# Low parts of sixteen weight units made by DVE instead of POOL, and complex tables doubled in four operations

**Profiler page.** One profiled execution on the slowest core, in us unless ns is written; L12 is line 12 of the kernel. 1 busy time (PEld: TensorE's weight loads), 2 busy tenths in 40 slices (PEclk: granted clock), 3 DMA queues, 4 the chain that ended last, 5 costly groups with the idle time before them and its releaser, 6 DMA issues.

```text
span 1733.7 us, 15205 instructions
## 1 busy us (share of the span) xinstructions
PE 1510.5 (87%) x4600; PEld 752.8 (43%) x4600; DVE 1195.1 (69%) x2625; ACT 731.2 (42%) x1879; POOL 676.0 (39%) x576
## 2 busy tenths in 40 slices
PE   7997999999988888888979898888888787889776
PEld 6886877675433333333424333333333232324222
DVE  8996665535877766676666676766666676666665
ACT  4331654201345444444544444444444454444443
POOL 5611412001644344434444444444444443444440
PEclk9998999999999999999999999999999999999999
DMA  6423421363999999999999999999999999999994
GB/s 222 112 59 79 122 85 49 146 267 113 420 422 421 421 421 421 422 421 422 422 421 422 421 421 421 422 421 422 420 421 420 422 416 423 415 421 407 422 421 201
DMA packets 92643, 591.23 MB, mean 341 GB/s; under 512 B 13696, under 2 KB 13824, under 8 KB 25728
## 3 DMA queue, kind: packets, MB, share of 16 engines
q0 software_dynamic: 75088, 541.10, 75.8%
q1 hardware_dynamic: 17184, 48.05, 8.1%
q10 hardware_dynamic: 288, 1.11, 0.2%
HBM read 584.85 MB, written 4.19 MB: 340 GB/s over the span
## 4 chain that ended last, share of the span: by engine, by line
DMA 42%; PE 35%; DVE 15%; ACT 5%; issue 2%; POOL 0%; SPq 0%; DVEq 0%; POOLq 0%
DMA arena<-in_peer_uv,idxU 41%; PE PS L979 16%; DVE arena L1042 8%; PE PS L945 5%; PE PS L724 4%; DVE arena L1458 4%; PE PS L920 3%; PE PS L908 2%; PE PS L851 1%; ACT arena L666 1%; PE PS L812 1%; ACT arena L660 1%; ACT L658 1%; ACT L651 1%; PE PS L831 1%
## 5 line engine op out<-in xcount | busy, mean ns | idle before, releaser
L979 PE MATMUL PS<-arena 128*128 128x512 f32 x2016 | 975.5, 618 | 189.9 <-ACT arena L666 188.0
L1458 DVE CUSTOM_DVE_ANT_0 arena<-arena 128x1024 f32<-128x1024 f32 x512 | 626.2, 1224 | 388.2 <-DMA arena<-in_peer_uv,idxU 388.1
L474 POOL DMA_INDIRECT arena<-in_peer_uv,idxU x512 | 569.0, 1111 | 831.0 <-PE PS L979 670.7
L979 PEld LDWEIGHTS PS<-arena 128*128 128x128 f32 x2016 | 362.3, 193 | 768.6 <-ACT arena L666 441.2
L658 ACT ACTIVATE arena<-acts 128x1 f32<-128x1 f32 x512 | 103.6, 202 | 664.5 <-DVE acts L1458 663.5
L1042 DVE TENSOR_TENSOR arena<-arena 128x256 f32<-128x256 f32 (+6 forms) x232 | 204.9, 897 | 35.5 <-ACT arena L596 30.3
L666 ACT ACTIVATE arena<-sq,arena 128x128 f32<-128x128 f32 x504 | 202.3, 401 | 16.5
L660 ACT ACTIVATE arena<-arena,gates 128x1 f32<-128x1 f32 x512 | 150.8, 295 | 16.6
L439 POOL TENSOR_TENSOR w_lo<-w_in_s,w_hi 128x1024 fp32r<-128x1024 f32 x33 | 84.1, 2550 | 163.0 <-ACT w_hi L549 162.9
L945 PE MATMUL PS<-arena 128*128 128x512 f32 x256 | 119.4, 593 | 0.4 <-DMA arena<-in_w_pq 0.4
L724 PE MATMUL PS<-x_hi,w_lo 128*128 128x512 f32 x256 | 104.0, 406 | 9.4 <-DVE x_lo L1042 8.8
(11 more groups left out here) (191 smaller groups left out, 1080.2 us busy)
## 6 DMA issues: line engine op xcount, KB each, us to landing
w_in_s<-in_w_units SPq DMA_DIRECT2D x36, 512.0 KB, 3.6
arena<-in_w_pq SPq DMA_DIRECT2D x8, 1024.0 KB, 16.8
arena<-in_peer_uv,idxU POOLq DMA_INDIRECT x512, 20.0
arena<-in_w_o SPq DMA_DIRECT2D x2, 2048.0 KB, 15.0
arena<-in_xT SPq DMA_DIRECT2D x4, 512.0 KB, 6.3
arena<-in_w_pa SPq DMA_DIRECT2D x1, 2048.0 KB, 8.2
arena<-in_w_pb SPq DMA_DIRECT2D x1, 2048.0 KB, 7.6
arena<-in_x SPq DMA_DIRECT2D x4, 512.0 KB, 5.3
```

The lines of the kernel that those rows point to most:

```text
L474: pool.indirect_dma_start(uv[b].rearrange("p a d -> p (a d)"), None, peer_uv, bass.IndirectOffsetOnAxis(idxU[n % 2][:, k:k + 1], 0)).then_ ...
L979: last = pe.matmul(PS[:, 4 + 2 * (tile % 2) + e], diag[:, m % NDIAG], uv[row_buffer(m)][:, 1, 512 * e:512 * e + 512], start=head == 0 and ...
L1458: dve.tensor_tensor_reduce(uv[b][:, 0], uv[b][:, 0], x1[:, n // HEADS], 1.0, 0.0, ALU.mult, ALU.add, acts[n % 2][:, k:k + 1]).then_inc(u_d ...
```

**Timings so far.**

| what | value |
|---|---|
| median of 3 runs | 1735.58 us (1735.33 to 1737.67) |
| the profiled execution | 1735.49 us, span 1733.7 us |
| busy over the span: PE, DVE, ACT, POOL | 1510.5, 1195.1, 731.2, 676.0 us |
| chain that ended last: DMA, PE, DVE, ACT | 42%, 35%, 15%, 5% |
| 0 to 50 us: PE, DVE, POOL busy | 40.56, 42.73, 31.52 us |
| 105 to 148 us: PE, DVE, POOL busy; granted clock | 34.08, 41.56, 12.29 us; 0.91 |
| 148 to 200 us: PE, DVE, POOL busy; granted clock | 50.09, 34.50, 18.06 us; 0.95 |

**Task.**

```python
# D_MODEL = 1024, SEQ = 512, S5: 32 groups x 16 channels, 64 complex states each
proj = x @ w_in[l]                      # 512 x 1024 by 1024 x 4608
u_s5, q_h, f_h, i_h, g_h, gate_a, gate_b = jnp.split(proj, split_at, axis=-1)
# S5: a complex diagonal scan over time, per group
lam_bar = jnp.exp(lam * dt)
b_bar = ((lam_bar - 1.0) / lam)[..., None] * b_mat
bu = jnp.einsum('bsgh,gph->sbgp', uf, b_bar)
_, states = lax.associative_scan(combine, (a, bu), axis=0)
y = jnp.real(jnp.einsum('sbgp,ghp->bsgh', states, c_mat)) + d_skip * uf
y = jax.nn.gelu(y); y = y * jax.nn.sigmoid(y @ w_glu + b_glu)
# beside it the HGRN2 branch; both gated, projected, added to x, layer norm
# then PEER: per token 8 heads x 16 experts, rows of peer_u and peer_v gathered from HBM
act = jax.nn.gelu(jnp.einsum('thkd,td->thk', peer_u[e], xb))
out = jnp.einsum('thk,thkd->td', gates * act, peer_v[e])
```

**Modification.** For units 3 to 18 the subtraction that makes `w_lo` moves from POOL's program to DVE's, placed at fixed points of the S5 chain; it signals on a semaphore of its own (`w_low_by_dve`), on which PE waits for these units and for unit 0. Units 1, 2 and 19 to 35 stay with POOL. The input matrices get four buffers instead of two, so DVE no longer waits for PE's turns before it writes pieces 2 and 3. The complex multiplication of six chained operations (`cmul`) becomes `extend`: real and imaginary parts are multiplied together in two operations over twice the elements, then one subtraction and one addition; it is used in the three steps of the powers and the six doublings of the tables.

```diff
--- before.py
+++ after.py
@@ -71,6 +71,7 @@
 PI = 3.1415925
 
 RING = 4
+DVE_LOW = (3, 19)
 TURN_AT = 10
 TOE_AT = 19
 AHEAD = 3
@@ -146,13 +147,14 @@
         X, Xs, CX, CXs, BB, BBs = (part(48 + 2 * i, [G, GH]) for i in range(6))
         s5_mat = part(48, [4 * G * GH])
         small = part(60, [G * 32])
-        Wnat = [part(176 + 4 * i, [8, L, GH]) for i in range(2)]
+        Wnat = [part(kb, [8, L, GH]) for kb in (176, 180, 144, 148)]
         wsum = part(192, [8, L, GH])
         uT = part(184, [CH, L, NC])
         S = part(176, [G, NC])
-        Ec, Es = part(64, [G, NC]), part(72, [G, NC])
+        E = part(64, [2, G, NC])
+        Ec, Es = E[:, 0], E[:, 1]
         turned_sum = part(192, [G, NC])
-        etmp = part(192, [G, NC // 2])
+        etmp = part(192, [2, G, NC // 2])
         Yc = part(64, [G, NC])
         wglu = part(72, [CH, W2])
         yT = part(176, [CH, L, NC])
@@ -264,6 +266,7 @@
         next_w_high = sem("next_w_high")
         w_high_ready = sem("w_high_ready")
         w_low_ready = sem("w_low_ready")
+        w_low_by_dve = sem("w_low_by_dve")
         unit_computed = sem("unit_computed")
         unit_taken = sem("unit_taken")
         dve_step = sem("dve_step")
@@ -429,7 +432,7 @@
             for m in range(1, AHEAD):
                 pool.wait_ge(next_w_high, m)
                 pool.tensor_tensor(w_lo[:, m], w_in_s[:, m], w_hi[:, m], ALU.subtract).then_inc(w_low_ready, 1)
-            split = [AHEAD]
+            split = [DVE_LOW[1]]
 
             def split_low(upto):
 
@@ -447,13 +450,10 @@
             for q in range(CH):
                 pool.wait_ge(unit_taken, U_S5 + q + 1)
                 pool.dma_start(zU[q], uT[:, q]).then_inc(zu_stored, 16)
-                split_low(AHEAD + q + 1)
             pool.wait_ge(zu_stored, 16 * CH)
             pool.wait_ge(masks_ready, 1)
             for tau in range(L):
                 pool.dma_start(Uc[GH * tau:GH * tau + GH], by_step(zU, tau)).then_inc(chunks_loaded, 16)
-            split_low(U_G)
-
             split_low(AFTER_SCAN + AHEAD)
 
             pool.wait_ge(s5_taken, 4)
@@ -693,12 +693,19 @@
 
         @block.tensor
         def _(pe):
+            def wait_low(m):
+
+                if m == 0 or DVE_LOW[0] <= m < DVE_LOW[1]:
+                    pe.wait_ge(w_low_by_dve, m - AHEAD + 2 if m else 1)
+                else:
+                    pe.wait_ge(w_low_ready, m if m < AHEAD else AHEAD + m - DVE_LOW[1])
+
             def unit(m):
 
 
                 pair = U_V <= m < U_G
                 first = m - (m - U_V) % 2 if pair else m
-                pe.wait_ge(w_low_ready, first + 2 if pair else m + 1)
+                wait_low(first + 1 if pair else m)
                 if U_V + 2 <= m < U_G:
                     pe.wait_ge(states_taken, 4)
                 elif m >= 2:
@@ -732,7 +739,7 @@
                         pe.wait_ge(in_taken, q - 1)
                     for a in range(4):
                         last = pe.transpose(PS[:, 2 + q % 2, a * P:(a + 1) * P],
-                                            Wnat[q // 2 % 2][:, 4 * (q % 2) + a].rearrange("p l h -> p (l h)"), ident)
+                                            Wnat[q // 2][:, 4 * (q % 2) + a].rearrange("p l h -> p (l h)"), ident)
                     last.then_inc(in_turned, 1)
 
             for m in range(U_S5, TURN_AT):
@@ -1041,19 +1048,23 @@
             def tt(o, a, b, op):
                 return dve.tensor_tensor(o, a, b, op)
 
-            def cmul(outr, outi, ar, ai, br, bi, t):
-                chain(tt(t, ar, br, ALU.mult))
-                chain(tt(outr, ai, bi, ALU.mult))
-                chain(tt(outr, t, outr, ALU.subtract))
-                chain(tt(t, ar, bi, ALU.mult))
-                chain(tt(outi, ai, br, ALU.mult))
-                chain(tt(outi, t, outi, ALU.add))
-
+            def extend(z, to, frm, n, at, t):
+
+                new, old = z[:, :, :, to:to + n], z[:, :, :, frm:frm + n]
+                br, bi = (z[:, a, :, at:at + 1].unsqueeze(1).to_broadcast([P, 2, G, n]) for a in range(2))
+                tt(new, old, br, ALU.mult)
+                chain(tt(t, old, bi, ALU.mult))
+                tt(new[:, 0], new[:, 0], t[:, 1], ALU.subtract)
+                chain(tt(new[:, 1], new[:, 1], t[:, 0], ALU.add))
+
+            def split_low(m):
+                dve.wait_ge(w_high_ready, m - AHEAD + 1)
+                tt(w_lo[:, m % RING], w_in_s[:, m % RING], w_hi[:, m % RING], ALU.subtract).then_inc(w_low_by_dve, 1)
 
             dve.wait_ge(w_in_loaded[0], 16)
             dve.tensor_copy(w_hi[:, 0], w_in_s[:, 0]).then_inc(first_w_high, 1)
             dve.wait_ge(first_w_high, 1)
-            tt(w_lo[:, 0], w_in_s[:, 0], w_hi[:, 0], ALU.subtract).then_inc(w_low_ready, 1)
+            tt(w_lo[:, 0], w_in_s[:, 0], w_hi[:, 0], ALU.subtract).then_inc(w_low_by_dve, 1)
             for i in range(4):
                 dve.wait_ge(x_high_ready, i + 1)
                 tt(x_lo[i][:, :, :], xTs[:, 2 * i:2 * i + 2], x_hi[i][:, :, :], ALU.subtract).then_inc(x_low_ready, 1)
@@ -1104,6 +1115,7 @@
             tt(sm(5), sm(5), sm(3), ALU.mult)
             chain(tt(sm(6), sm(6), sm(3), ALU.mult))
             chain(dve.tensor_scalar(sm(6), sm(6), sgn, None, ALU.mult))
+            split_low(3)
 
             wr = sm(5).unsqueeze(2).to_broadcast([P, G, GH])
             wi = sm(6).unsqueeze(2).to_broadcast([P, G, GH])
@@ -1116,30 +1128,29 @@
             chain(tt(tmp, X, wi, ALU.mult))
             chain(tt(BBs, BBs, tmp, ALU.subtract))
             chain(dve.tensor_scalar(CX, CX, nsgn, None, ALU.mult))
+            split_low(4)
 
             for lo, n in ((1, 1), (2, 2), (4, 4)):
-                def power(a, k0, kn):
-                    return a[:, :, k0:k0 + kn]
-                t3 = Wnat[1].rearrange("p a l h -> p (a l h)")[:, 0:G * n].rearrange("p (g k) -> p g k", g=G)
-                br = prw[:, :, lo:lo + 1].to_broadcast([P, G, n])
-                bi = piw[:, :, lo:lo + 1].to_broadcast([P, G, n])
-                cmul(power(prw, lo + 1, n), power(piw, lo + 1, n), power(prw, 1, n), power(piw, 1, n), br, bi, t3)
+                t3 = Wnat[1].rearrange("p a l h -> p (a l h)")[:, 0:2 * G * n]
+                extend(pw, lo + 1, 1, n, lo, t3.rearrange("p (a g k) -> p a g k", a=2, g=G))
+                if n == 2:
+                    split_low(5)
 
             for k in range(L):
                 dve.tensor_copy(rpr[:, :, L - 1 - k], prw[:, :, k])
                 last = dve.tensor_scalar(rpi[:, :, L - 1 - k], piw[:, :, k], sgn, None, ALU.mult)
             chain(last)
+            split_low(6)
             for q in range(4):
                 gs = slice(8 * q, 8 * q + 8)
-                if q >= 2:
-                    dve.wait_ge(in_turned, 2 * (q - 1))
                 full = [P, 8, L, GH]
-                tt(Wnat[q % 2], BB[:, gs, :].unsqueeze(2).to_broadcast(full),
+                tt(Wnat[q], BB[:, gs, :].unsqueeze(2).to_broadcast(full),
                    rpr[:, gs].unsqueeze(3).to_broadcast(full), ALU.mult)
                 chain(tt(wsum, BBs[:, gs, :].unsqueeze(2).to_broadcast(full),
                          rpi[:, gs].unsqueeze(3).to_broadcast(full), ALU.mult))
-                chain(tt(Wnat[q % 2], Wnat[q % 2], wsum, ALU.add))
+                chain(tt(Wnat[q], Wnat[q], wsum, ALU.add))
                 dve.engine_nop().then_inc(in_matrices, 1)
+                split_low(7 + q)
 
             def squared(cr, ci, c, si):
                 tt(sm(6), c, c, ALU.mult)
@@ -1151,6 +1162,7 @@
             squared(sm(9), sm(8), sm(4), sm(5))
             squared(sm(4), sm(5), sm(9), sm(8))
 
+            split_low(11)
             for q in range(4):
                 gs = slice(8 * q, 8 * q + 8)
                 full = [P, 8, L + 1, GH]
@@ -1159,16 +1171,20 @@
                 chain(tt(wtmp, CXs[:, gs, :].unsqueeze(2).to_broadcast(full),
                          piw[:, gs].unsqueeze(3).to_broadcast(full), ALU.mult))
                 tt(Wout[:, gs], Wout[:, gs], wtmp, ALU.subtract).then_inc(out_matrices, 1)
+                if q < 2:
+                    split_low(12 + q)
+            split_low(14)
+            split_low(15)
 
             dve.wait_ge(chunk_states, 4)
             dve.tensor_copy(Ec[:, :, 0], sm(4))
             chain(dve.tensor_copy(Es[:, :, 0], sm(5)))
             for lv in range(DOUBLINGS):
                 n = 1 << lv
-                low, high = slice(0, n), slice(n, 2 * n)
-                cmul(Ec[:, :, high], Es[:, :, high], Ec[:, :, low], Es[:, :, low],
-                     Ec[:, :, n - 1:n].to_broadcast([P, G, n]), Es[:, :, n - 1:n].to_broadcast([P, G, n]),
-                     etmp[:, :, low])
+                extend(E, n, 0, n, n - 1, etmp[:, :, :, 0:n])
+                if lv == 4:
+                    split_low(16)
+            split_low(17)
 
             for j in range(4):
                 gs = slice(8 * j, 8 * j + 8)
@@ -1182,6 +1198,8 @@
                                                   ALU.mult, ALU.add)
```

(2 more changed lines are left out.)

**After the run.** Faster: a run takes 0.62% less time than it did.

The changed kernel took 1726.16 us (median of 5 runs, 1722.06 to 1728.18) beside 1735.54 us for the kernel before (1735.21 to 1737.67); the ratio is 0.9938, with a 95% interval of 0.9928 to 0.9949. That is 9.4 us less, against 11 us forecast. Its profiled execution took 1728.18 us, span 1726.4 us. A later series of 5 runs gave 1726.20 us; the kernel before took 1737.37 us beside it, a ratio of 0.9944 (0.9931 to 0.9958).

What follows compares the result with a forecast made beforehand. Between 130 and 157 us DVE's chain through S5 tables, doublings and scans was taken to bound the kernel. PE's gain of 12 us, minus 1.4 for late low parts, gave about 11 us: 1724.5 us, range 1721 to 1730.

Steps and rivals of the forecast that it cites:

- GpSimd's subtractions hold VectorE: In doublings and scans: a DVE operation that meets a POOL subtraction is held about 2.2 us; three holds in doublings, 6.6 us.
- What VectorE gains ahead of the chunk states is lost: Before the doublings: DVE must wait for PE's chunk states, done at 100.3 us, so only 0.8 us of earlier start remains.
- The sum for the last scan: End of DVE's S5 chain: holds removed and shorter doublings, less added low parts, bring it about 10 us sooner, at 137.5 us.
- The four-operation doublings: In the table doublings: 36 operations become 24 with the same elements, about 2.3 us less.
- Two more holds go from the scans, 4.3 us: In DVE's scans after the doublings: two further holds by POOL subtractions disappear, saving 4.3 us.
- What TensorE gains at the scans: At L785: 8.7 us of waits, 1 to 2 us of half clock, next unit 5.54 instead of 7.26; 12 us in all.
- Late low parts of units 3 and 4: Behind long pieces of DVE's chain: these low parts reach PE late by about 0.7 us each, minus 1.4 us.
- What follows is released by TensorE and moves along: After the scans and the unit behind them: later work shifts earlier with PE, keeping about 11 us.

**Why the prediction was nearly right, and where its steps missed.**

**The main cause.** TensorE (PE in the rows) no longer waits for VectorE (DVE) at the scans of the S5 branch. These waits were 8.7 us in three pieces; they are gone, the four matmul pairs and the unit behind them run at full clock, and TensorE is 12.46 us ahead once unit 18 is done. VectorE's last scan ends at 138.1 us instead of 147.8. Two savings on VectorE do this together: the low parts of units 3 to 18 have left GpSimd (POOL), so that three of its subtractions no longer hold VectorE in the doublings (6.5 us), and a doubling has four operations instead of six (3.4 to 3.7 us). They overlap, because TensorE's own work allows no more than these 12.5 us or so. With the low parts back on GpSimd alone, TensorE still gained 8.6 us at unit 18 and the kernel's ratio to the kernel before was 0.9940; with the six-operation doublings alone put back it gained 7.6 us and the ratio was 0.9952. The changed kernel took 1726.2 us against 1735.5 before, a ratio of 0.9938. The intervals of these three ratios overlap; it is the traces that tell the three apart.

**GpSimd's subtractions hold VectorE: right, and shown directly.** Three GpSimd subtractions into a tile that nothing reads, beside the doublings, made VectorE's unchanged operations 5.6 us longer (13.02 and 8.63 us instead of 9.15 and 6.88), and of the 0.62% that the change had won the kernel kept 0.28%, some 6 us less (ratio 0.9972). The Trainium skill, "SBUF — State Buffer", section "Who interferes with whom", says that a VectorE instruction with two SBUF inputs contends with a GpSimd instruction that reads SBUF, and that the one that issues first holds the shared ports for its whole length. The traces agree in both directions: a VectorE operation of 32 elements that takes about 0.2 us took 2.33 us beside a subtraction of 2.42 us, and a GpSimd subtraction of 2.4 us that began 0.2 us behind a VectorE operation took 4.43 us. It stood back there for two VectorE operations in a row, while in the kernel before, begun just as late, it got in between the same two; what decides this stays open.

**What VectorE gains ahead of the chunk states is lost: right.** It waits 14.10 us for them now, and the doublings begin 1.1 us sooner (0.8 was forecast), although TensorE has the chunk states ready 1.2 us later.

**The sum for the last scan: right in total, from terms that missed both ways.** Forecast was 137.5 us, measured 138.1. The four-operation doublings were put at 2.3 us and are worth 3.4 to 3.7 us (26.02 to 22.57 us with the holds in both, 19.8 to 16.0 with the holds in neither). "Two more holds go from the scans, 4.3 us" was wrong: the first of these is the low part of unit 19, which stays on GpSimd, and eight scans still took 3.72 us instead of 1.56. The second belongs to unit 20, which stays there as well; it disappears from the scans only because they are over when it comes, and it does so with the low parts of units 3 to 18 on GpSimd too. That is also why putting the low parts back on GpSimd cost less than expected: a kernel time of 1732 to 1734 us was expected and 1727.3 measured.

**What TensorE gains at the scans: the forecast was 12 us less 1.4 for late low parts, 10.6 (called 11); measured were 12.46 at the end of unit 18.** The waits were 8.7 us, as forecast. The four matmul pairs took 3.84 us instead of 6.42, since two of them had run at half clock at 2.08 us each: 2.6 us, where 1 to 2 was forecast. The unit behind them took 5.45 us instead of 7.26: 1.8 us, where 1.7 was forecast. Against it stand 0.6 us by which TensorE reached the scans later.

**Late low parts of units 3 and 4: right in kind, too dear.** 1.4 us was forecast; TensorE waits 0.6 us in two waits and is 0.6 us late at the scans.

**"What follows is released by TensorE and moves along": the step that failed.** Of 12.46 us, 4.84 were given back between 183 and 202 us, where TensorE ran a matmul level and two units, at half clock, 1.2 GHz, from about 184 to 194 us, after a wait of 1.9 us for the first HGRN level; 1.73 us came again between 244 and 259 us, where by the traces GpSimd's subtraction no longer got in between two VectorE operations; no run isolates this. What is left is 9.35 us at the twelfth gather; the medians differ by 9.4. That the forecast of 11 us lies 1.6 us from this is partly luck: it was 1.9 us too low at unit 18, and behind unit 18 a net loss of 3.1 us was put at nothing. That the clock would not have fallen without the idle stretch is shown: three unused matmuls in that wait kept the clock at full, the level and its two units took 3.66 + 10.98 us instead of 6.16 + 13.42, the twelfth gather came 4.8 us sooner, and the kernel took 1723.3 us, a ratio of 0.9929. A second kernel with the same matmuls, with the low parts on GpSimd, did the same. The times show less of it than the traces (0.9929 against 0.9938 and 0.9944), and their intervals overlap. The idle stretch alone isn't enough for the fall: the kernel before had the same 1.9 us wait and kept the full clock. The Trainium skill, "TensorE: Matmul & The Clock Gate", section "What's actually happening", says that the gate passes half or all of the pulses by how busy the array has been recently; the two levels agree with the granted 0.50 and 1.00. What the kernel before had beyond that wait to keep the full clock, and why one and the same 2.5 us wait at the scans was followed by half clock in one execution and not in another, stays open.

**The four buffers of input matrices.** In the kernel before VectorE has no wait for TensorE's turns in the listed waits, so they removed none; no run has them, or leaves them out, alone.

**What to carry to other kernels.**

When two savings work on the same wait, take each back alone before crediting one of them: here either kept 7.6 to 8.6 of 12.5 us, since the other engine's own work was the cap. List by unit which of a helper's operations really move, and by time which later ones still meet the chain. And when an engine is pulled forward by several microseconds, follow the granted clock through the next stretches, and look at the order in which two engines get a shared port; both changed here, some 50 and 110 us behind the scans.

**What the runs showed of the hardware that was not expected.**

- Half clock moved instead of vanishing: from about 140 to 154 us before to 184 to 194 us after, 4.84 us there, behind a wait of only 1.9 us. In the three kernels that had some waits left at the scans (low parts on GpSimd, six-operation doublings, GpSimd beside the doublings), the level and its two units took 17.95 to 17.97 us together, between the 14.74 of the kernel before and the 19.58 of the one after.
- A lock on the ports works in both directions: GpSimd's subtraction, 2.4 us alone, took 4.43 us when it waited for two VectorE operations of 1.2 us each. In the kernel before GpSimd got in between the two, and VectorE needed 4.54 us for what takes 2.35. The first order stands in all seven traces with the change or a part of it, the second only in the kernel before.
- Two operations over twice the elements cost less than four over the single count, by 3.4 to 3.7 us over six doublings, although the elements are the same; the forecast was 2.3. Four operations wait for fewer hand-offs from one to the next as well, and no run tells the two parts of the saving apart.
